# Scaling the sample tile's x behind the first two angle operations, and the early reciprocals ahead of their table operations

### What is the reference?

```python
h  = rmsnorm(x, norm_mix)
u  = (h @ w_in).reshape(nb, ns, 32, 16)            # 1024 -> 512
dt = exp(log_step)[:, None]
mag, ang = exp(lam_re * dt), lam_im * dt
lb_re, lb_im = mag * cos(ang), mag * sin(ang)      # powers of these give the tables of the scan
bu = einsum('bsgc,gpc->bsgp', u, coef * b)         # complex
# associative scan over bu, Re(C x) + d u, gelu, GLU, residual, then the experts
```

### Which lines change?

The scaling into `x0g` moves from behind the angle operations to behind the first two of them, with its two waits. In the loop over t the reciprocal of step t - 1 stands ahead of the step's table operations for t = 2, 3, 4; for t = 1 it stays behind them. Nothing is added or taken away.

```diff
             ch(tt(lrdt, lr, dt_, ALU.mult))
             ch(tt(ang, li, dt_, ALU.mult))
+            dve.wait_ge(S["x_in0"], 16)
+            dve.wait_ge(S["gm_in"], 16)
+            tt(x0g, x0, gm_sb[:, :].unsqueeze(2).to_broadcast([P, KD, ST]), ALU.mult).then_inc(S["xl_done"], 1)
...
-            dve.wait_ge(S["x_in0"], 16)
-            dve.wait_ge(S["gm_in"], 16)
-            tt(x0g, x0, gm_sb[:, :].unsqueeze(2).to_broadcast([P, KD, ST]), ALU.mult).then_inc(S["xl_done"], 1)
             for k in range(KD):
                 w1_lo(k)
             x_lo(1)
...
             for t in range(1, TA):
                 if t < TA - 1:
                     x_lo(t + 1)
+                if 2 <= t <= CATCH:
+                    x_factor(t - 1)
                 if t == 1:
                     powers()
...
-                if t <= CATCH:
+                if t == 1:
                     x_factor(t - 1)
                 if t >= CATCH:
                     x_factor(t)
```

### What did one profiled run look like?

The page is one execution under the profiler, slowest core; times in us unless marked ns, Lnnn a source line. Parts: engine busy times, 40 slices in busy tenths (PEclk is TensorE's granted clock), DMA queues, the critical chain, the costliest instruction groups (busy, mean ns, idle before and its releaser), DMA issues.

```text
span 837.9 us, 15253 instructions
## 1 busy us (share of the span) xinstructions
PE 788.5 (94%) x4234; PEld 620.9 (74%) x4234; DVE 596.1 (71%) x1129; ACT 412.5 (49%) x770; POOL 322.2 (38%) x416
## 2 busy tenths in 40 slices
PE   5999999999999999999858999999999999999983
PEld 4878876656778787787646888888888888878762
DVE  7997789996534364547855688678876788876863
ACT  6466753124335453442414566446664476665631
POOL 3900001002000002305243567766666666666532
PEclk9999999999999999999977999999999999999996
DMA  8465315888743242433356577675856768875822
GB/s 311 143 212 191 126 22 161 228 170 204 277 151 127 100 151 89 140 124 105 118 196 224 166 266 278 227 264 190 313 193 220 276 222 309 291 254 198 289 95 79
DMA packets 57401, 161.29 MB, mean 192 GB/s; under 512 B 21584, under 2 KB 26192, under 8 KB 50640
## 3 DMA queue, kind: packets, MB, share of 16 engines
q1 hardware_dynamic: 34032, 112.99, 41.6%
q0 software_dynamic: 22976, 47.05, 16.1%
q10 hardware_dynamic: 288, 0.03, 0.0%
HBM read 129.06 MB, written 62.40 MB: 228 GB/s over the span
## 4 chain that ended last, share of the span: by engine, by line
PE 43%; DVE 3%; issue 3%; DVEq 1%; ACT 1%; ACTq 1%; POOL 0%; POOLq 0%
PE pbig L1321 8%; PE pbig L1322 8%; PE pbig L1325 8%; PE pbig L1340 4%; PE pbig L1341 4%; PE pbig L1342 4%; PE pbig L1294 4%; PE pbig L1333 1%; DVE WL L1924 0%; DVE hh L1777 0%; ACT WH L912 0%; ACT xgH L922 0%; DVEq L2024 0%; PE pbig L1310 0%; ACTq L280 0%
## 5 line engine op out<-in xcount | busy, mean ns | idle before, releaser
L1321 PE MATMUL pbig<-WH,xgH 128*128 x312 | 128.6, 412 | 1.4 <-ACT xgH L922 1.4
L1322 PE MATMUL pbig<-WL,xgH 128*128 x312 | 124.5, 399 | 0.0
L543 POOL DMA_INDIRECT records<-rec,at_rec x34 | 34.8, 1024 | 196.0 <-DVEq L1917 186.9
L1241 PE MATMUL pbig<-w2H,ysH 128*128 128x512 f32 x256 | 105.2, 411 | 0.0
L1242 PE MATMUL pbig<-w2L,ysH 128*128 128x512 f32 x256 | 100.7, 393 | 0.0
L1243 PE MATMUL pbig<-w2H,ysL 128*128 128x512 f32 x256 | 100.4, 392 | 0.0
L607 POOL DMA_INDIRECT x_sums<-xg,recs x36 | 71.7, 1993 | 42.0 <-DVE xg L2021 36.5
L1924 DVE SCALAR_TENSOR_TENSOR WL<-WR,gf_p,WH 128x512 f32 (+1 forms) x128 | 86.1, 746 | 0.1
L912 ACT ACTIVATE WH<-WR,gf_p 128x512 f32 (+1 forms) x128 | 80.4, 711 | 1.6
L1325 PE MATMUL pbig<-WH,xgL 128*128 x312 | 79.1, 396 | 0.0
L2021 DVE SCALAR_TENSOR_TENSOR xg<-pbig,recs,xg 128x1024 f32<-128x1024 f32 x39 | 49.9, 1280 | 30.1 <-PE pbig L1342 30.1
(11 more groups left out here) (334 smaller groups left out, 1716.0 us busy)
## 6 DMA issues: line engine op xcount, KB each, us to landing
WR<-in_w_gu SPq DMA_DIRECT2D x32, 1024.0 KB, 6.9
WR<-in_w_dn SPq DMA_DIRECT2D x16, 1024.0 KB
xT<-in_x_cols SPq DMA_DIRECT2D x16, 512.0 KB, 3.6
low<-in_x_rows SPq DMA_DIRECT2D x16, 512.0 KB, 4.3
U<-in_x_rows SPq DMA_DIRECT2D x16, 512.0 KB, 5.3
x_mid<-x SPq DMA_DIRECT2D x16, 512.0 KB, 2.7
x_sums<-x SPq DMA_DIRECT2D x16, 512.0 KB, 4.3
w<-in_w_out SPq DMA_DIRECT2D x1, 4096.0 KB, 13.7
```

What stands on the lines that cost most here:

```text
L1241: pe.matmul(pbig[:, n, :], ysH[b][:, k, :], w2H[n][:, k, :], start=(k == 0), stop=False)
L1321: pe.matmul(pbig[:, 6, :], xgH[b][:, k, :], WH[:, ds(off + k * 2 * DE, 2 * DE)], start=(k == 0), stop=False)
L1322: pe.matmul(pbig[:, 6, :], xgH[b][:, k, :], WL[:, ds(low_ + k * 2 * DE, 2 * DE)], start=False, stop=False)
```

### How long did it take before?

| what | value |
|---|---|
| median of 3 runs | 838.98 us (837.78 to 839.27) |
| profiled execution, its own time | 839.68 us |
| its span in the profile | 837.9 us |
| TensorE (PE) busy | 788.5 us, 94% of the span |
| VectorE (DVE) busy | 596.1 us, 71% |
| ScalarE (ACT) busy | 412.5 us, 49% |
| mean granted clock of TensorE | 0.977 |

### What was predicted before the run?

TensorE was taken to bound the kernel until about 117 us, through the input projection's tiles. 838.98 - 2.05 - 1.01 = 835.9 us; with the chance of a better clock it said 835.4, range 832.6 to 837.9.

### Faster or slower?

About level: a run takes 0.39% less time than it did.

The changed kernel took 835.65 us (median of 12 runs, 832.46 to 837.96), the kernel before 839.12 us (12 runs, 837.78 to 841.3) beside it: ratio 0.9961, 95% interval 0.9946 to 0.9975. So it is faster, by 3.5 us of medians.

What follows compares the result with a forecast made beforehand.

Steps and rivals of the forecast that it cites:

- The scaling of the sample tile gains 2.05 us: Start of the input projection: sample product ends near 12.25, tile 1 starts near 12.9 instead of 14.95 us, 2.05 us gained.
- The early reciprocal takes away 1.01 us of TensorE's idle: ScalarE's wait until the reciprocals at 41.58: with that reciprocal ahead of the table, conversion follows tile 4's end; 1.01 us goes.
- The sum simply adds the two: Whole kernel: both moves' gains are subtracted from the time before, 838.98 - 2.05 - 1.01 = 835.9 us.
- The half-clock stretch near 52 us may vanish with the idle gap: TensorE after idle gap and tiny transposes: some 3 us at half clock may vanish, about 2 us more; two chances in five.
- VectorE's remainders still come in time: Input projection: with TensorE about 3 us ahead, VectorE's weight remainders still arrive in time and its later waits for ScalarE shrink.

### Why was the prediction right, and where a step of it failed?

The main cause of the outcome: TensorE, which bounds the first stage (the projection of x, until the state product starts), begins its tiles about 2 us earlier, and it keeps that lead because the reciprocal that ScalarE waited for no longer stands behind 5 us of table operations. Together this makes 3.3 us at tile 7 (51.19 and 47.85 us in the two traces). What is behind passes it through, apart from stretches at half clock that shift the lead by 1 to 2 us and nearly cancel in this pair: the spans differ by 3.2 us, the medians by 3.5 (839.12 and 835.65 us). The clock does not make it: run again, the changed kernel took 836.0 us beside 840.3, at nearly the same mean granted clock over all runs (0.9793 and 0.9789).

The forecast was 835.4 us. That it came so near is in part luck: the second time the gain was 4.3 us, and half a microsecond of the forecast stood for the clock, by a step that failed.

- *The scaling of the sample tile gains 2.05 us, since tile 1 then waits for its converted x and not for the sample product.* This held in the pair of traces: tile 1 started at 14.92 before and at 12.93 after, with a wait of 1.72 us for ScalarE's conversion, which ended at 12.88 behind a load. The sample product took 5.32 us instead of 6.45, which no longer matters, for it ends at 11.2, ahead of that conversion. Other traces show that the size is not fixed: with the old order tile 1 started at 14.01 to 15.00 us (three traces), with the new one at 12.73 to 13.46 (five), 1.5 us between the means.
- *The early reciprocal takes away 1.01 us of TensorE's idle.* The mechanism held: ScalarE's wait for the reciprocal fell from 4.51 to 1.26 us and the idle before tile 6 is gone. The size was somewhat low. The lead grew by 1.3 us there, from 2.03 at tile 5 to 3.34 at tile 7: besides the idle, the overlap of two matmuls was lost and the first matmuls behind it were slower.
- *The sum simply adds the two.* The sum holds for both moves together, but the prediction did not see that the scaling keeps its gain only with the reciprocal. With the scaling alone moved, TensorE's idle before tile 6 grew from 1.01 to 2.01 us, and the time was that of before (ratio 1.0006, 0.9992 to 1.0021): TensorE only reached the late reciprocal sooner. With the reciprocals alone moved the idle went, but the ratio was 0.9996 (0.9977 to 1.0014), an interval that still holds a gain of 1 us. With both moves but the step-4 reciprocal put back the idle was 2.15 us and the ratio 0.9988 (0.9973 to 1.0003); with the scaling and only this reciprocal moved the kernel took 835.0 us, beside 836.0 for the whole change. So on top of the scaling this reciprocal is worth about 2 us by the idle, not 1, and 2.3 us by the times (0.9961 for the whole change against 0.9988 without it, each good to about 1.3 us). Each move alone shows even less in the time than in its trace; in both cases the mean granted clock over all runs was 0.977, beside 0.979 for the kernel before, by an estimate up to 1.7 us (0.002 of 839). Why it was lower is open.
- *The half-clock stretch near 52 us may vanish with the idle gap, about 2 us more, two chances in five.* This is the step that failed. The stretch was indeed absent in both traces of the changed kernel, and it cost 1.58 us, not 2; but it is not tied to the gap. (Two chances in five of 2 us are 0.8 us, which gives 835.1 and not 835.4.) It appeared with no gap, in the kernel with the reciprocals alone moved (near 50 us) and in the one with the scaling and one reciprocal (48.9 us), and stayed away with a gap of 2.01 us, in the kernel with the scaling alone moved. Four of the eight traces taken of these kernels have it, and five of eight have another near 412 to 420 us, the changed kernel in one of its two traces. In the pair first compared the one near 52 us went and the one near 412 came, so the clock gave little net. In three of the four the clock fell within about 1 us behind the tiny transposes, in the fourth 1.3 us behind a gap of 2.15 us; yet the other four traces hold the same transposes and have no such fall. What makes the clock fall is open.
- *VectorE's remainders still come in time.* They did: TensorE waited for none of them, and VectorE's waits for ScalarE's conversions between 40 and 122 us fell from 11.0 to 6.7 us.

The granted clock stood at 0.50 and 1.00 in these stretches, the two levels of 1.2 and 2.4 GHz, with values between only where a stretch of the table is mixed. The Trainium skill, in "TensorE: Matmul & The Clock Gate", Part 1, says that the gate that follows TensorE's activity knows just these two, and the traces agree. It also says there that the number of slow matmuls at the start differs from run to run of one kernel. The sample product agrees with that: it took 6.45 us in one trace and 5.63 in another of kernels that lead up to it in the same way, with matmuls of one form between 379 and 689 ns. The granted clock reads 1.00 there all the same, so in this place the table does not show the slow matmuls.

### What carries over to other kernels?

When a change lets the bounding engine start earlier, look for the next thing that it waits for on a schedule of its own; here a tiny reciprocal behind 5 us of filler operations took back half of a 2 us lead, and taking it ahead of the filler was worth twice what its idle time before had shown. Put small operations that another engine waits for ahead of long ones that nobody needs yet. And take a stretch at half clock that one trace shows and the next does not (1.58 us each here) out of the comparison before reading a gain from a stage's end: of the 4.9 us at the end of the first stage, 3.3 us were the change.

### What did the runs show of the hardware that was not expected?

TensorE's clock fell to half for several microseconds with no idle time since tile 1 ahead of it: in the kernel with the scaling and one reciprocal moved TensorE was busy for 2.00 of 2.00 us in each stretch from 46 to 52 us, 2.1 us of it with tiny transposes of 8 rows, and the clock fell at 48.9. In the first stage this cost about 1.6 us each time, at places that change between traces: at 44.4, 48.9, near 50 or near 52 us, or not at all.

Tile 1's start depends on when its x lands: with the scaling moved it came at 12.73 to 13.46 us in five traces, always behind a conversion that had waited for its load, whatever the sample product's 5.3 to 6.3 us.
